# First attention's scores as three split products, with single output and transposed buffers

## The diff under test

The staged queries and keys of a head are split into a high part (ScalarE, `split_hi`) and a low part (VectorE, `split_lo`), and a score block becomes three float32r products per component, the components alternating; the narrowest block is 256 columns wide instead of 128. To make room, `qk_raw`, `pT` and `o_raw` have one buffer each instead of two. `stage` is freed by `split_lo` instead of the scores. The turn of head n-1 comes before the weighted sum of head n.

```diff
-        qk_raw = [at(f"qk_raw{j}", [P, 2, 2, S], F32, xb_at + (16 + 8 * j) * K) for j in range(2)]
+        qk_raw = at("qk_raw", [P, 2, 2, S], F32, xb_at + 16 * K)
...
+        qk_parts = [at(f"qk_parts{s}", [P, 2, 2, S], F32R, (G, xb_at)[s] + 24 * K) for s in range(2)]
+        probs = [at(f"probs{s}", [P, 2, ROWLEN], F32, G + (32 + 10 * s) * K) for s in range(2)]
+        pT = at("pT", [P, ROWLEN], F32, G + 52 * K)
+        o_raw = at("o_raw", [P, QT, P], F32, G + 57 * K)
...
# SyncE, stage_diff: and later loads are issued in another order between the stagings
                 if pair:
-                    sp.wait_ge(score_done, 8 * (n - 1))
+                    sp.wait_ge(qk_lo, n - 1)
...
# TensorE, diff_scores
                 if i == 0:
-                    pe.wait_ge(stage_full[n % 2], 64 * (n // 2 + 1))
+                    pe.wait_ge(qk_lo, n + 1)
...
-                q = slice(P * i, P * i + P)
-                for comp in range(2):
-                    rows = slice(64 * comp, 64 * comp + 64)
-                    pe.matmul(ps[banks + comp][:, 0:P * (i + 1)], stage[n % 2][rows, 0, q],
-                              stage[n % 2][rows, 1, 0:P * (i + 1)], start=True, stop=True).then_inc(score_done, 1)
+                q, wide = slice(P * i, P * i + P), max(P * (i + 1), 2 * P)
+                for q_part, k_part in ((0, 0), (0, 1), (1, 0)):
+                    for comp in range(2):
+                        rows = slice(64 * comp, 64 * comp + 64)
+                        mm = pe.matmul(ps[banks + comp][:, 0:wide], qk_parts[n % 2][rows, q_part, 0, q],
+                                       qk_parts[n % 2][rows, k_part, 1, 0:wide],
+                                       start=(q_part + k_part == 0), stop=(q_part == 1))
+                        if q_part == 1:
+                            mm.then_inc(score_done, 1)
...
# TensorE, diff_step
                 diff_scores(n + 1, 2)
+                if n >= 1:
+                    turn(o_raw, n - 1, X["diff_o"] + n - 1)
                 diff_weighted(n)
                 diff_scores(n + 1, 3)
-                if n >= 1:
-                    turn(o_raw[(n - 1) % 2], n - 1, X["diff_o"] + n - 1)
...
# ScalarE
+            def split_hi(n):
+                act.wait_ge(stage_full[n % 2], 64 * (n // 2 + 1))
+                if n >= 2:
+                    act.wait_ge(score_done, 8 * (n - 1))
+                act.activation(qk_parts[n % 2][:, 0, :, :], stage[n % 2][:, :, :], ACT.Copy).then_inc(qk_hi, 1)
             hi(2, 0, 2)
             hi(3, 0, 4)
+            for n in range(2):
+                split_hi(n)
...
             def diff_step(n):
                 c = head_chunk(n)
+                if 1 <= n < HEADS - 2:
+                    split_hi(n + 1)
...
                 diff_exp(n + 1, 1)
+                if n == HEADS - 3:
+                    split_hi(n + 2)
...
# VectorE, rope_part: the source of the stagings is single
-                    if pair >= 2 and s == 0:
+                    if pair and s == 0:
                         for par in range(2):
-                            dve.wait_ge(stage_full[par], 64 * (pair - 1))
+                            dve.wait_ge(stage_full[par], 64 * pair)
...
+            def split_lo(n):
+                dve.wait_ge(qk_hi, n + 1)
+                dve.tensor_tensor(qk_parts[n % 2][:, 1, :, :], stage[n % 2][:, :, :], qk_parts[n % 2][:, 0, :, :].bitcast(F32),
+                                  ALU.subtract).then_inc(qk_lo, 1)
             lo(3, 1)
+            for n in range(2):
+                split_lo(n)
             lo(4, 0)
...
# VectorE, diff_step
                     diff_combine(n)
+                if n >= 1:
+                    split_lo(n + 1)
                 if c is not None:
                     lo(c + 1, (c + 1) % 2)
...
+                for i in range(3):
+                    diff_min(n + 1, i)
+                    if n == HEADS - 3 and i == 1:
+                        split_lo(n + 2)
```

More of the change, by code:

```diff
@@ L210, in build @@
         K = 1024
-        qk_raw = [at(f"qk_raw{j}", [P, 2, 2, S], F32, xb_at + (16 + 8 * j) * K) for j in range(2)]
+        qk_raw = at("qk_raw", [P, 2, 2, S], F32, xb_at + 16 * K)
         v_tok = at("v_tok", [P, QT, D], F32, G)
         stage = [at(f"stage{s}", [P, 2, S], F32, G + (16 + 4 * s) * K) for s in range(2)]
[L218 to L221, removed]
+        qk_parts = [at(f"qk_parts{s}", [P, 2, 2, S], F32R, (G, xb_at)[s] + 24 * K) for s in range(2)]
+        probs = [at(f"probs{s}", [P, 2, ROWLEN], F32, G + (32 + 10 * s) * K) for s in range(2)]
+        pT = at("pT", [P, ROWLEN], F32, G + 52 * K)
+        o_raw = at("o_raw", [P, QT, P], F32, G + 57 * K)
+        cos_r, sin_r = (at(n, [P, S], F32, G + (59 + 2 * j) * K) for j, n in enumerate(("cos_r", "sin_r")))
         rope_even, rope_odd = at("rope_even", [P, S], F32, rstd_at), at("rope_odd", [P, S], F32, sq_at + 2 * K)
@@ L337, in build @@
         score_done = sem("score_done")
+        qk_hi = sem("qk_hi")
+        qk_lo = sem("qk_lo")
         score_free = [sem(f"score_free{c}") for c in range(2)]
@@ L442, in stage_diff @@
                         sp.dma_start(stage[par][64 * comp + 32 * hf:64 * comp + 32 * hf + 32, :, :],
-                                     qk_raw[pair % 2][rows, hf, :, :]).then_inc(stage_full[par], 16)
+                                     qk_raw[rows, hf, :, :]).then_inc(stage_full[par], 16)
             for part, full in ((FIRST, first_full), (SECOND, raw_full[0])):
@@ L454, in _ @@
             stage_diff(1)
-            for c in range(6, 9):
+            for c in range(6, 8):
                 load(c, c % 2)
[L457 to L460, removed]
+            stage_diff(2)
+            stage_diff(3)
+            load(8, 0)
+            load(9, 1)
+            stage_diff(4)
+            load(10, 0)
+            stage_diff(5)
+            for c in range(11, 14):
+                load(c, c % 2)
             stage_diff(6)
@@ L785, in diff_weighted @@
                         pe.wait_ge(bank_free[CHUNK_BANKS[c] + u], CHUNK_USE[c] + 1)
-                weighted(pT[n % 2], v_tok, n, n, oc_done)
+                weighted(pT, v_tok, n, n, oc_done)
             def diff_step(n):
@@ L856, in _ @@
                     out_part(u, ks)
-            turn(o_raw[n % 2], n, X["diff_o"] + n)
+            turn(o_raw, n, X["diff_o"] + n)
             for u in range(2):
@@ L1191, in diff_exp, with copy_pT, diff_copy_o, diff_square @@
                                    accum_out=rowsum[:, par, j:j + 1]).then_inc(score_free[comp], 1)
-            def copy_pT(pT, par, n):
+            def copy_pT(n):
                 for j, i in enumerate(TR_ORDER):
                     act.wait_ge(tr_done, 4 * n + TR_BANK[j])
-                    if j == 0 and not (isinstance(n, int) and n < 2):
-                        act.wait_ge(o_done, n - 1)
-                    act.activation(pT[par][:, OFF[i]:OFF[i] + P * (i + 1)], PT[i],
+                    if j == 0 and n:
+                        act.wait_ge(o_done, n)
+                    act.activation(pT[:, OFF[i]:OFF[i] + P * (i + 1)], PT[i],
                                    ACT.Copy).then_inc(ptc_done, 1)
-            def diff_copy_o(par, n):
+            def diff_copy_o(n):
                 act.wait_ge(o_done, n + 1)
-                if not (isinstance(n, int) and n < 2):
-                    act.wait_ge(ot_done, n - 1)
-                act.activation(o_raw[par][:, :, :].rearrange("p a b -> p (a b)"), O_PS[:, :],
+                if n:
+                    act.wait_ge(ot_done, n)
+                act.activation(o_raw[:, :, :].rearrange("p a b -> p (a b)"), O_PS[:, :],
                                ACT.Copy).then_inc(oc_done, 1)
-            def diff_square(par, n):
+            def diff_square(n):
                 act.wait_ge(orstd_done, n)
                 act.wait_ge(oc_done, n + 1)
-                act.activation(o_sq[:, :], o_raw[par][:, :, :].rearrange("p a b -> p (a b)"), ACT.Square).then_inc(sqo_done, 1)
+                act.activation(o_sq[:, :], o_raw[:, :, :].rearrange("p a b -> p (a b)"), ACT.Square).then_inc(sqo_done, 1)
             def head_hi(dst, n, n0, scale):
@@ L1227, in diff_step @@
                 if n >= 0:
-                    copy_pT(pT, n % 2, n)
+                    copy_pT(n)
                 values = c is not None and not is_rope(c)
@@ L1242, in diff_step @@
                 else:
-                    diff_copy_o(n % 2, n)
+                    diff_copy_o(n)
                 diff_exp(n + 1, 3)
@@ L1249, in _ @@
             head_hi(xb_hi, HEADS - 3, 0, gsub[:, 0:1])
-            diff_square(0, HEADS - 2)
+            diff_square(HEADS - 2)
             c = C["wo_a"] + 2
+            act.wait_ge(qk_lo, HEADS)
             act.wait_ge(raw_full[c % 2], 16 * (c // 2 + 1))
             act.activation(whi[2][:, :], raw[c % 2][:, :], ACT.Copy).then_inc(whi_done, 1)
-            copy_pT(pT, 1, HEADS - 1)
+            copy_pT(HEADS - 1)
             head_hi(xb_hi, HEADS - 2, 0, gsub[:, 0:1])
```

(34 more changed lines are left out.)

## The computation

```python
def block(args):
    q_blk, i = args
    s = jnp.einsum('bqhcd,bkhcd->bhcqk', q_blk, k).astype(jnp.float32) * scale
    s = jnp.where(causal_mask(i, S)[None, None, None], s, -jnp.inf)
    p = jax.nn.softmax(s, axis=-1)
    a = p[:, :, 0] - lam * p[:, :, 1]
    return jnp.einsum('bhqk,bkhe->bqhe', a.astype(v.dtype), v)
```

## The kernel as it stood

| | |
|---|---|
| time, median of 3 runs | 1848.92 us (1848.75 to 1849.71) |
| the profiled execution: time, span | 1847.23 us, 1845.3 us |
| TensorE busy | 1812.0 us, 98% of the span |
| VectorE, ScalarE, GpSimd busy | 48%, 33%, 29% |
| mean granted TensorE clock | 0.999 |
| first score matmul | at 69.8 us |
| stretch 100 to 120 us: TensorE, VectorE, ScalarE busy | 19.89, 12.95, 9.09 us |

### Its profile

The page is one execution under the profiler, slowest core; times in us unless marked ns, Lnnn a source line. Parts: engine busy times, 40 slices in busy tenths (PEclk is TensorE's granted clock), DMA queues, the critical chain, the costliest instruction groups (busy, mean ns, idle before and its releaser), DMA issues.

```text
span 1845.3 us, 22117 instructions
## 1 busy us (share of the span) xinstructions
PE 1812.0 (98%) x8596; PEld 1480.4 (80%) x8598; DVE 887.3 (48%) x1223; ACT 607.9 (33%) x872; POOL 531.7 (29%) x340
## 2 busy tenths in 40 slices
PE   9999999999999999999999999999999999999998
PEld 8877788888888876788888888877787888888876
DVE  5556463333335766543333334499655432333366
ACT  4345422222223335422222224234435332222252
POOL 1122255142235430153223245332122220210222
PEclk9999999999999999999999999999999999999999
DMA  6322122222322224225232222412122222232231
GB/s 205 112 79 83 67 92 92 91 92 91 114 91 91 92 96 141 93 92 127 97 107 91 91 96 89 140 62 76 46 80 91 91 91 92 94 111 91 91 115 69
DMA packets 36465, 177.70 MB, mean 96 GB/s; under 512 B 4488, under 2 KB 11176, under 8 KB 17320
## 3 DMA queue, kind: packets, MB, share of 16 engines
q1 hardware_dynamic: 34128, 172.97, 28.0%
q10 hardware_dynamic: 2264, 3.72, 1.0%
HBM read 161.99 MB, written 3.67 MB: 90 GB/s over the span
## 4 chain that ended last, share of the span: by engine, by line
PE 88%; DVE 7%; issue 2%; POOL 1%; ACT 1%; DMA 0%; SPq 0%; DVEq 0%; ACTq 0%; POOLq 0%
PE ps L517 23%; PE ps L519 23%; PE ps L518 23%; PE ps L556 3%; PE ps L557 3%; PE ps L567 3%; PE ps L754 1%; PE ps L717 1%; DVE wlo L1568 1%; PE ps L765 1%; PE ps L908 1%; PE ps L1020 1%; PE ps L918 1%; DVE idx_score L2003 1%; DVE top L2001 1%
## 5 line engine op out<-in xcount | busy, mean ns | idle before, releaser
L1568 DVE TENSOR_TENSOR wlo<-raw,whi 128x2048 fp32r<-128x2048 f32 x137 | 334.4, 2441 | 308.0 <-ACT whi L1126 305.4
L517 PE MATMUL ps<-xb,whi 128*128 128x512 f32 x992 | 388.7, 392 | 4.9 <-DVE xb L1729 1.6
L1126 ACT ACTIVATE whi<-raw 128x2048 fp32r<-128x2048 f32 x146 | 278.7, 1909 | 343.1 <-PE ps L519 250.1
L519 PE MATMUL ps<-xb,wlo 128*128 128x512 f32 x992 | 386.2, 389 | 0.0
L518 PE MATMUL ps<-xb,whi 128*128 128x512 f32 x992 | 386.1, 389 | 0.0
L517 PE MATMUL ps<-xa_hi,whi 128*128 128x512 f32 x788 | 308.7, 392 | 0.8 <-ACT probs L1189 0.7
L519 PE MATMUL ps<-xa_hi,wlo 128*128 128x512 f32 x788 | 306.8, 389 | 0.0
L518 PE MATMUL ps<-xa_lo,whi 128*128 128x512 f32 x788 | 306.8, 389 | 0.0
L517 PEld LDWEIGHTS ps<-xb,whi 128*128 128x128 f32 x992 | 186.3, 188 | 47.1 <-issue 6.1
L519 PEld LDWEIGHTS ps<-xb,wlo 128*128 128x128 f32 x992 | 186.2, 188 | 38.9
L518 PEld LDWEIGHTS ps<-xb,whi 128*128 128x128 f32 x992 | 186.3, 188 | 38.2 <-issue 0.2
(11 more groups left out here) (324 smaller groups left out, 2437.2 us busy)
## 6 DMA issues: line engine op xcount, KB each, us to landing
raw<-wst SPq DMA_DIRECT2D x149, 1024.0 KB, 4.9
stage<-qk_raw SPq DMA_DIRECT2D x32, 128.0 KB, 2.3
h<-xT ACTq DMA_DIRECT2D x4, 512.0 KB, 8.0
mla_qn<-q_nope SPq DMA_DIRECT2D x8, 256.0 KB, 2.7
mla_v<-v_tok SPq DMA_DIRECT2D x8, 256.0 KB, 2.7
outT<-h SPq DMA_DIRECT2D x8, 256.0 KB, 2.0
bias_scratch<-bias_rows ACTq DMA_DIRECT2D x1, 1536.0 KB
raw<-wst SPq DMA_DIRECT2D x2, 512.0 KB, 5.1
```

What stands on the lines that cost most here:

```text
L517: pe.matmul(out, lhs_hi, rhs_hi, start=first, stop=False)
L519: return pe.matmul(out, lhs_lo, rhs_hi, start=False, stop=last)
L1126: act.activation(whi[slot][:, :], raw[slot][:, :], ACT.Copy).then_inc(whi_done, 1)
L1568: dve.tensor_tensor(wlo[slot][:, :], raw[slot][:, :], whi[slot][:, :].bitcast(F32), ALU.subtract).then_inc(wlo_done, 1)
```

## Forecast, written ahead of the run

TensorE was taken to bound the stretch. 4 us saved against 5.1 lost gave 1 us slower, counted as no change: 1850 us, 1845 to 1856 at 8 in 10; faster 0.24, the same 0.48, slower 0.28.

## Timing with the edit

The edit cost 0.77% of the run time.

The kernel with the change takes 1862.53 us (median of 4 runs, 1860.85 to 1864.97), the kernel before 1848.84 us: a ratio of 1.0077, 95% interval 1.0063 to 1.0090. It is 13.7 us slower. The profiled execution has a span of 1858.9 us, 13.6 us more than before. TensorE's busy time is all but the same (1812.9 against 1812.0 us); the new time is idle time, and a stretch in which TensorE works at half clock.

What follows compares the result with a forecast made beforehand.

Steps and rivals of the forecast that it cites:

- Each of the three later rotary steps (1, 3 and 4) should lose 1.2 us.: VectorE's queue: the subtraction stands ahead of what the second score block's exponential waits for; 1.2 us a step, 3.6 us lost.
- About 1.5 us lost: Sixth step: single staging source and ScalarE's early copy put staging, copy and subtraction in series before head 6's scores; 1.5 us.
- 0.5 us a head, 4 us in all: TensorE's score blocks: side-by-side split products take 2.2 to 2.8 us a head instead of 2.96; 4 us saved.
- The strongest way to slower: Score blocks: components' split products not side by side, 3.8 us a head instead of 2.5, near 1860 us; any slower outcome 0.28.
- The single output and transposed buffers look free.: Output and transposed buffers, one each: claimed to cost nothing, since the turn comes earlier too.

## Looking back

### Why the prediction was wrong

The prediction was 1850 us, no change; the kernel took 1862.53, 13.7 us more than before. The main cause is where the new split of a head's queries and keys (the copy on ScalarE and the subtraction on VectorE) stands in these engines' queues, above all in step 3, the step in which the score blocks change banks: there TensorE waited 5.98 us for it and then worked 3.7 us at half clock, and the step lost 6.54 us. (Step n of TensorE holds the scores of head n+1; a rotary step also projects a query or key chunk.) With that one head's split moved a step earlier, its work unchanged, the kernel took 1855.84 us. With the splits of heads 0 to 5 out of the way and head 6's copy behind the next chunk's rounding it took 1849.66, a ratio to before of 1.0007 (0.9997 to 1.0016). So the loss is one of order. What the added work and the single buffers still cost there is about what the split products give back, some 2 us; no run has them alone.

- **"Each of the three later rotary steps (1, 3 and 4) should lose 1.2 us."** The reason given was a subtraction ahead of the second score block's minimum in VectorE's queue. Right for two of the steps and wrong for step 3, and this is the step that failed. Steps 1 and 4 lost 1.17 us each (about 1.4 with the shorter score blocks left out of account). Step 3 lost 6.54, and at the first score block, not the second. The code says that in this step the next head's first score block is issued before the projection, and the trace of before has it there, 1.65 us after the previous head's last block (138.06 after 136.41) instead of 7.4 to 8.1 us as in the steps before it. The prediction took one step's timeline for all. In step 3 a split that stands behind the previous head's combine was ready only 5.98 us after TensorE wanted it. With the split a step earlier, head 4's second block went from 9.35 to 2.74 us behind before.
- **No term for the clock.** The idle stretch brought the granted clock to 0.50 for the work behind it. With the idle time filled by transposes, the clock stayed at 1.00 and the stretch behind it took 10.37 us in place of 12.14: 1.8 us of the loss. Two other executions with the same wait took 13.03 and 12.89 us for it.
- **No term for the start.** The first two heads' splits were put ahead of the rounding of projection chunk 4, and wait there for a staging DMA; TensorE then waits 1.9 us for chunk 4's low part, and the first score block comes 2.2 us late. With the order turned round it came 0.1 us late (69.88 against 69.77 us).
- **"About 1.5 us lost" in the sixth step (step 5)**, from staging, copy and subtraction in series before head 6's scores. Right in mechanism, too small: 3.13 us. The copy's wait of 3.16 us for its staging holds up not only the scores (1.19 us) but also the transposed copies (0.86) and the next chunk's low part, and through it the next block (1.12). The forecast priced the chain to the scores alone. The single staging source, which it named too, has no visible part in this: the staging is issued 2.2 us after the start of head 5's last score block, against 2.6 us before.
- **"0.5 us a head, 4 us in all" saved.** Right in kind, twice too much: by the lengths of the score blocks it is 0.25 us a head, 2.0 in all. With the scores put back to one full float32 product per component, the stretch of the eight heads took 3.1 us longer, 0.75 us of which was a longer half clock in step 3. The components do run side by side (0.44 ns a column for a pair). But the fixed cost of a block is 0.21 us, where some 0.1 was taken from no row; the full float32 block has 0.20 as well, and why a block has it is open.
- **"The strongest way to slower": split products that do not run side by side.** It did not happen. That the time came near the 1860 us given for it is chance; the reason is another.
- **"The single output and transposed buffers look free."** Nothing speaks against it: with the orders mended, and these buffers single, the time is that of before, and none of TensorE's waits in that trace is for them. They were not tried alone.

The sum of the steps, in the profiled executions: start 2.01, step 0 -0.24, step 1 1.17, step 2 0.03, step 3 6.54, step 4 1.17, step 5 3.13, step 6 -0.22, which is 13.59 us, and the spans differ by 13.6.

### What to carry to other kernels

When a change puts a new producer between a buffer and its consumer, look up the consumer's place in every step of a software pipeline, and not in one typical step: the step with another order (a change of banks, the first, the last) sets the price. Put the new work a step earlier, where its engine already stands idle; here that was worth 6.7 us for one head, and with all orders mended no loss was left that can be measured. In a kernel bound by TensorE an idle stretch can cost more than its length: behind the wait of 5.98 us, work of 10.37 us took 12.14, since TensorE did its first part at half clock.

### What was not expected of the hardware

Even a short wait can bring the clock down, and not every time. The wait of the second block in step 4 was 1.81 us in the profiled execution of the kernel with the change and 1.80 us in that of the kernel with head 4's split moved. In the first the granted clock stayed at 1.00, and the next block followed after 3.54 us (178.49 to 182.03); in the second it fell, and the block came after 5.09 us (171.88 to 176.97). The windows of the second:

```profile
170.00:172.00 2.00, 0.20 (x3) 0.15 (x4) 1.15 (x6) 0.81 (x4) 1.57 (x2) 1.00 1.01 422
172.00:174.00 2.00, 2.00 (x11) 1.53 (x12) 0.87 (x4) 0.97 (x4) 0.00 (x0) 0.72 0.06 25
174.00:176.00 2.00, 2.00 (x6) 1.61 (x5) 0.00 (x0) 0.05 (x1) 0.00 (x0) 0.50 0.00 0
176.00:178.00 2.00, 2.00 (x13) 1.25 (x13) 0.20 (x1) 0.00 (x0) 0.00 (x0) 0.93 0.00 0
```

So here a wait of under 2 us cost its length, or its length and 1.55 us. The start shows the same: TensorE's wait of 1.9 us for chunk 4's low part left the granted clock at 1.00 in the kernel with the change, and the first score block came at 71.97 us; in the run with full float32 products and in that with the splits of heads 2 to 5 moved, where the start is the same, the clock fell behind it (0.66 and 0.75 from 60 to 64 us), and the block came at 73.50 and 73.77. This fits the spread of the kernel with the change, 4.1 us between its fastest and slowest of 4 runs, against 2.8 us of before; but 15 later runs of the kernel before spread over 3.2 us too, and that the clock makes the spread was not shown.
